# Compression of cached rows: one float32 product against rounded products on halves of TensorE's array

**Profiler page.** One profiled execution on the slowest core, in us unless ns is written; L12 is line 12 of the kernel. 1 busy time (PEld: TensorE's weight loads), 2 busy tenths in 40 slices (PEclk: granted clock), 3 DMA queues, 4 the chain that ended last, 5 costly groups with the idle time before them and its releaser, 6 DMA issues. The chain is left out here.

```text
span 1757.9 us, 32955 instructions
## 1 busy us (share of the span) xinstructions
PE 1673.5 (95%) x11975; PEld 1435.2 (82%) x11975; DVE 1147.0 (65%) x2535; ACT 781.6 (44%) x1652; POOL 426.6 (24%) x546
## 2 busy tenths in 40 slices
PE   6999999999998989988878999999999999999999
PEld 5999999788886856555546877999999999977887
DVE  6632248776676745565354368887778788687885
ACT  6322453777775535445334234322322232365342
POOL 1321111776664643343341001000000000040000
PEclk9999999999999999999998999999999999999999
DMA  6623111121001366566674231322222332593343
GB/s 164 106 98 115 47 43 26 28 50 27 18 12 37 88 250 199 168 210 230 210 258 173 73 99 64 115 91 97 90 90 94 107 113 84 175 383 96 93 120 108
DMA packets 158859, 204.25 MB, mean 116 GB/s; under 512 B 55110, under 2 KB 109423, under 8 KB 158674
## 3 DMA queue, kind: packets, MB, share of 16 engines
q1 hardware_dynamic: 136058, 121.66, 23.3%
q0 software_dynamic: 22368, 80.46, 13.2%
q10 hardware_dynamic: 312, 0.52, 0.1%
HBM read 164.69 MB, written 37.90 MB: 115 GB/s over the span
## 5 line engine op out<-in xcount | busy, mean ns | idle before, releaser
L3073 PE MATMUL banks<-u_sum,w_sum 128*128 128x264 f32 x2904 | 358.1, 284 | 2.7 <-DVE w_sum L3104 2.7
L3073 PEld LDWEIGHTS banks<-u_sum,w_sum 128*128 128x128 f32 x2904 | 355.0, 189 | 4.4 <-DVE w_sum L3104 4.3
L494 PE MATMUL banks<-u_parts_mix,w_in_parts 128*128 128x352 f32 x1440 | 248.2, 329 | 3.4 <-DVE u_parts_mix L877 3.4
L494 PEld LDWEIGHTS banks<-u_parts_mix,w_in_parts 128*128 128x128 f32 x1440 | 232.0, 189 | 8.5 <-DVE u_parts_mix L877 3.8
L2177 ACT ACTIVATE turned<-banks 128x512 f32<-128x512 f32 (+1 forms) x136 | 78.7, 587 | 144.7 <-PE banks L2040 116.7
L2052 PE MATMUL banks<-turned,cmp_w 128*128 128x512 f32 x256 | 133.8, 605 | 6.7 <-DVE turned L2179 3.7
L3412 PE MATMUL banks<-wd_hi,gd_hi 128*128 128x512 f32 x308 | 120.2, 390 | 1.4 <-DVE gd_lo L3443 1.0
L3412 PE MATMUL banks<-wd_lo,gd_hi 128*128 128x512 f32 x308 | 120.0, 390 | 0.0
L2040 PEld LDWEIGHTS banks<-consts,rows_grouped 128*128 128x128 f32 x512 | 64.4, 144 | 68.0 <-issue 59.8
L3412 PE MATMUL banks<-wd_hi,gd_lo 128*128 128x512 f32 x308 | 119.9, 389 | 0.0
L3300 POOL DMA_DIRECT2D rest_whole<-g_rest x1 | 0.6, 594 | 466.6 <-issue 466.6
(11 more groups left out here) (474 smaller groups left out, 3440.6 us busy)
## 6 DMA issues: line engine op xcount, KB each, us to landing
gd_whole<-g_sums SPq DMA_DIRECT2D x77, 256.0 KB, 2.7
g_sums<-silu_gate SPq DMA_DIRECT2D x55, 256.0 KB, 2.1
w_gate_raw<-in_w_gate SPq DMA_DIRECT2D x11, 1024.0 KB, 5.5
w_up_raw<-in_w_up SPq DMA_DIRECT2D x11, 1024.0 KB, 5.3
w<-in_w_down POOLq DMA_DIRECT2D x33, 256.0 KB, 19.2
w_in_raw<-in_w_in SPq DMA_DIRECT2D x29, 256.0 KB, 3.4
g_sums<-s SPq DMA_DIRECT2D x22, 256.0 KB, 2.3
x_tile<-in_x_prompt SPq DMA_DIRECT2D x8, 512.0 KB, 4.5
```

The costliest lines, as they stand in the source:

```text
L494: mm = nc.tensor.matmul(bank[:, 0:PIECE], w[:, pb, :], u[:, pa, k, tokens(p)], start=(k == 0 and (pa, pb) == TERMS[0]), stop=(k == KT - 1 ...
L3073: mm = nc.tensor.matmul(bank(tg, i), wp[side, p][:, a, k, :], m.u[tg, i, b][:, k, :], start=(k == 0 and (a, b) == TERMS[0]), stop=(k == kh ...
```

**Timings so far.**

| what | value |
|---|---|
| time, median of 3 runs | 1761.43 us (1761.41 to 1762.59) |
| profiled execution: its time, its span | 1759.75 us, 1757.9 us |
| busy: TensorE, its weight loads | 1673.5 us (95%), 1435.2 us (82%) |
| busy: VectorE, ScalarE, GpSimd | 1147.0 us, 781.6 us, 426.6 us |
| ScalarE's and VectorE's copy of a fill, mean | 587 ns and 691 ns |
| granted TensorE clock, mean | 0.988 of full |
| the compression's product (L2052), first and last start | 631.1 us and 854.1 us |
| TensorE busy, from 657 to 722 us | 65.0 of 65 us, at clock 1.00 |
| DMA engines' busy share, 631 to 644 and 683 to 696 us | 0.96 and 0.65 |

**Computes.**

```python
def compress(rows, pe, w1, w2):
    B, L = rows.shape[:2]
    n_sub = L // CMP_STRIDE
    n_part = CMP_BLOCK // CMP_STRIDE
    n_blk = n_sub - n_part + 1
    sub = rows[:, :n_sub * CMP_STRIDE].reshape(B, n_sub, CMP_STRIDE, ATT_KV_HEADS, HEAD_DIM)
    u = jnp.einsum('bnsgd,jsdh->bjngh', sub, w1.reshape(n_part, CMP_STRIDE, HEAD_DIM, CMP_HIDDEN))
    pre = jnp.einsum('sd,sdh->h', pe, w1)
    for j in range(n_part):
        pre = pre + u[:, j, j:j + n_blk]
    return jnp.einsum('bngh,hd->bngd', jax.nn.silu(pre), w2)
```

**Modification.**

- Chunks are no longer regrouped. A transpose takes one token of a chunk, both heads, so a transposed tile has head 0 in rows 0 to 63 and head 1 in rows 64 to 127; a fill is two tokens.
- Every compression fill is copied by ScalarE, rounded to the fast format (the high part); VectorE subtracts it from the PSUM bank (the low part). Weights are split in the same way, in 8 pieces during the first fills.
- A product is three rounded terms (high by high, high by low, low by high) for each of two tokens and each of two heads: 12 products of 64 rows by 256 columns, where the two heads stand on the two row halves of the array and write to two PSUM banks.
- Shift, addition and projection come one fill later; the value weights are loaded at the start of this stage, not in the one before; ring slots come free on the transposes, not on the regrouping. The window's values are loaded after the last unit; banks and buffers are reassigned.

```diff
     sb = Region(nc, m.work_end, m.mix_start)
     w = m.cmp = Buffers()
-    w.w1 = sb("cmp_w1", [P, 2, 8, 2, CHID])
+    w.raw = sb("cmp_w1_k", [P, CSTRIDE, 2, CHID])
+    w.low = nc.alloc_sbuf_tensor_at("cmp_w1_k_lo", [P, CSTRIDE, 2, CHID], F32R, offset=m.work_end)
     return w
+
+
+def load_cmp_weights(sp, io, raw, kv, loaded):
+
+    for j in range(2):
+        for half in range(2):
+            sp.dma_start(raw[64 * half:64 * half + 64, :, j, :],
+                         io.cmp_w1[0, kv, CSTRIDE * j:CSTRIDE * (j + 1), :, :].rearrange("t d h -> d t h")).then_inc(loaded, 16)
...
-                for kv in range(2):
-                    for j in range(2):
-                        src = io.cmp_w1[0, kv, 16 * j:16 * (j + 1), :, :].rearrange("(q s) d h -> (s d) q h", s=2)
-                        sp.dma_start(w.w1[:, kv, :, j, :], src).then_inc(s.cmp_loaded, 16)
+                load_cmp_weights(sp, io, w.raw, 0, s.cmp_loaded)
...
+    project_at = {at["comp", u, 7] + (6 if u == 9 else 5): u for u in range(16)}
...
+    cmp_bank = lambda u, g: m.bank[((0, 1), (6, 7))[u % 2][g]]
...
-            return order[f][2] % 2 == 1 or order[f][2] == 4
+            return True
...
+                load_cmp_weights(sp, io, w.raw_v, 1, s.w1_in)
...
-                            pool.wait_ge(s.grouped, 4 * hb + 2 * h + sh + 1)
+                            pool.wait_ge(s.turned, at["comp", hb, 4 * h + 3] + 1)
...
-                        G = 2 * u + q // 4
-                        pe.wait_ge(s.grouped, 2 * G + 2)
-                        pieces = [(w.xr[:, G % 2, h, g * 512 + (q % 4) * P:g * 512 + (q % 4 + 1) * P], P)
-                                  for g in range(NG) for h in range(2)]
+                        if q % 4 == 0:
+                            for h in range(2):
+                                chunk_here(pe, ("comp", u, q // 4, h))
+                        pieces = [(ring(("comp", u, q // 4, h))[:, (2 * (q % 4) + t) * P:(2 * (q % 4) + t + 1) * P], P)
+                                  for t in range(2) for h in range(2)]
...
                 def compress(f, u, q):
                     copied(pe, f)
+                    if u < 2 and q % 2 == 0:
+                        pe.wait_ge(s.w1_lo, 4 * u + q // 2 + 1)
                     if q == 0:
-                        if u == 11:
+                        if u == 12:
                             pe.wait_ge(s.w_taken, 1)
-                        elif u == 12:
                             pe.wait_ge(s.s_taken, 4)
                         elif u >= 2:
                             pe.wait_ge(s.added, 2 * u - 2)
-                    mm = nc.tensor.matmul(m.bank[u % 2][:, :], m.cmp.w1[:, u % 2, q, :, :].rearrange("p j h -> p (j h)"),
-                                          w.fill[:, f % SLOTS, :], start=(q == 0), stop=(q == 7))
+                    hi, lo = w.fill_hi[:, f % SLOTS, :], w.fill_lo[:, cmp_number[f] % LOWS, :]
+                    for t in range(2):
+                        for i, (weights, x) in enumerate(((w.w1_hi, hi), (w.w1_hi, lo), (w.w1_lo, hi))):
+                            for g in range(NG):
+                                rows = slice(64 * g, 64 * g + 64)
+                                mm = nc.tensor.matmul(cmp_bank(u, g)[:, 0:256], weights(u % 2, 2 * q + t)[rows, :],
+                                                      x[rows, 256 * t:256 * t + 256], start=(q == 0 and t == 0 and i == 0),
+                                                      stop=(q == 7 and t == 1 and i == 2))
                     mm.then_inc(s.used, 1)
...
-                    if f - 4 in LAST:
-                        project(LAST[f - 4])
...
+                    if f in project_at:
+                        project(project_at[f])
...
+                def w1_hi(piece):
+                    if piece == 4:
+                        act.wait_ge(s.w1_in, 16 * 4)
+                    kv, tokens = piece // 4, slice(4 * (piece % 4), 4 * (piece % 4) + 4)
+                    hi = w.hi_v[:, tokens, :, :] if kv else w.hi_k[piece // 2][:, 4 * (piece % 2):4 * (piece % 2) + 4, :, :]
+                    raw = w.raw_v if kv else m.cmp.raw
+                    nc.scalar.activation(hi, raw[:, tokens, :, :], ACT.Copy).then_inc(s.w1_hi, 1)
+
+                w1_hi(0)
...
-                    if f - 2 in LAST:
-                        shift(LAST[f - 2])
+                    if f % 2 == 0 and f // 2 + 1 < 8:
+                        w1_hi(f // 2 + 1)
+                    if f == 15:
+                        ssd_roots()
                     if f - 3 in LAST:
-                        hidden(LAST[f - 3])
+                        shift(LAST[f - 3])
+                    if f - 4 in LAST:
+                        hidden(LAST[f - 4])
...
-                def group(G, h):
-                    u, sh = divmod(G, 2)
-                    chunk = ("comp", u, sh, h)
-                    chunk_here(dve, chunk)
-                    if G >= 2:
-                        dve.wait_ge(s.turned, at["comp", (G - 2) // 2, 4 * (G % 2) + 3] + 1)
-                    nc.vector.tensor_copy(w.xr[:, G % 2, h, :].rearrange("p (g s d) -> p g s d", g=NG, s=8),
-                                          ring(chunk).rearrange("p (s g d) -> p g s d", g=NG, s=8)
-                                          ).then_inc(s.grouped, 1)
+                def low_part(f):
+                    n = cmp_number[f]
+                    dve.wait_ge(s.copied_a, copies_before[f])
+                    if n >= LOWS:
+                        used(dve, "comp", (n - LOWS) // 8, (n - LOWS) % 8)
+                    nc.vector.tensor_tensor(w.fill_lo[:, n % LOWS, :], m.bank[3 + f % 3][:, :], w.fill_hi[:, f % SLOTS, :].bitcast(F32),
+                                            ALU.subtract).then_inc(s.split, 1)
+
+                def w1_lo(piece):
+                    dve.wait_ge(s.w1_hi, piece + 1)
+                    kv, tokens = piece // 4, slice(4 * (piece % 4), 4 * (piece % 4) + 4)
+                    hi = w.hi_v[:, tokens, :, :] if kv else w.hi_k[piece // 2][:, 4 * (piece % 2):4 * (piece % 2) + 4, :, :]
+                    raw, low = (w.raw_v, w.low_v) if kv else (m.cmp.raw, m.cmp.low)
+                    nc.vector.tensor_tensor(low[:, tokens, :, :], raw[:, tokens, :, :], hi.bitcast(F32), ALU.subtract
+                                            ).then_inc(s.w1_lo, 1)
...
-                for G in range(2):
-                    for h in range(2):
-                        group(G, h)
+                w1_lo(0)
                 for f in range(n_fills + 2):
                     for k in range(W_SPLIT_EARLY):
                         if f == at["weights", 1, 5 + 2 * k]:
                             w_out_lo(k)
                     if f < n_fills and not ACT_FILLS[f]:
                         copy(dve, f)
-                    if f + 4 in first_of and first_of[f + 4] >= 2:
-                        group(first_of[f + 4], 0)
-                    if f + 3 in first_of and first_of[f + 3] >= 2:
-                        group(first_of[f + 3], 1)
-                    if f - 2 in LAST:
-                        add(LAST[f - 2])
+                    if f in cmp_number:
+                        low_part(f)
+                    if f % 2 == 0 and f // 2 + 1 < 8:
+                        w1_lo(f // 2 + 1)
+                    if f - 3 in LAST:
+                        add(LAST[f - 3])
```

More of the change, by code:

```diff
@@ L1850 @@
 SSD_STORES = 16 * (4 * DB // 2 + 4)
-SLOTS = 8
+SLOTS, LOWS = 8, 4
 HW_ = CSTRIDE * DKV // 2
@@ L1905, in sample_attention @@
     LAST = {at["comp", u, 7]: u for u in range(16)}
+    project_at = {at["comp", u, 7] + (6 if u == 9 else 5): u for u in range(16)}
     END = [at["comp", 8 * hb + 7, 7] for hb in range(2)]
     LAST_OF_FOURTH = at["comp", 3, 7]
-    first_of = {at["comp", u, 4 * sh]: 2 * u + sh for u in range(16) for sh in range(2)}
+    cmp_number = {at["comp", u, q]: 8 * u + q for u in range(16) for q in range(8)}
+    cmp_bank = lambda u, g: m.bank[((0, 1), (6, 7))[u % 2][g]]
+    out_bank = lambda hb, other: m.bank[((0, 1), (7, 6))[hb][other]]
     n_fills = len(order)
@@ L1922, in sample_attention @@
     copies_before = [sum(1 for x in ACT_FILLS[:f + 1] if x == ACT_FILLS[f]) for f in range(n_fills)]
-    with stage(nc, "zeroed q_placed turned copied_v copied_a used grouped w2_in win_k_in win_v_in shifted added hidden_done projected "
+    with stage(nc, "zeroed q_placed turned copied_v copied_a split used w1_in w1_hi w1_lo imp_taken w2_in win_k_in win_v_in shifted added hidden_done projected "
                    "taken squared k_sums k_rstd k_normed c_scored c_ready c_exp c_weights imp_done masked "
@@ L1928, in copied @@
         def copied(engine, f):
-            engine.wait_ge(s.copied_a if ACT_FILLS[f] else s.copied_v, copies_before[f])
+            if f in cmp_number:
+                engine.wait_ge(s.split, cmp_number[f] + 1)
+            else:
+                engine.wait_ge(s.copied_a if ACT_FILLS[f] else s.copied_v, copies_before[f])
```

(110 more changed lines are left out.)

**Estimate beforehand.** TensorE bounds the compression stretch: 0.43 us transposes, 0.72 us products and 0.24 us shape change make 1.39 us a fill, 0.09 us more, about 12 us over 128 fills, plus zero to 3 us at the start: 1775 us, 1747 to 1803.

**Outcome.**

| what | before | after |
|---|---|---|
| time, median | 1761.42 us (1758.2 to 1762.59, 4 runs) | 1787.49 us (1775.4 to 1790.45, 4 runs) |
| profiled execution's span | 1757.9 us | 1785.2 us |
| mean granted clock | 0.988 | 0.988 |
| TensorE busy | 1673.5 us | 1698.9 us |

The account below looks back on a forecast made before the run.

Parts of the forecast that it names:

- TensorE sets the pace there; 0.01 us per fill is 1.3 us of the kernel: Compression stretch: TensorE runs without gaps at 1.30 us a fill over 128 fills, and the ScalarE and VectorE copies fit beside it.
- Six pairs of products in 0.72 us, if the halves overlap: Compression fill: twelve rounded products of 256 columns run as six side-by-side pairs, about 0.12 us each, saving 0.15 us per fill.
- The change of shape costs 0.24 us, as with the products on quarters: Compression fill: gaps between transposes and row-half products, 0.10 us ahead of the products and 0.14 us behind them.
- Regrouping and low part are hidden behind TensorE: Compression stretch: dropping the regrouping and adding VectorE's low part, about 0.69 us, leave TensorE's pace unchanged.
- The start costs zero to 3 us: Stage start: regrouping goes, weight splitting comes, and the second weight array loads beside the gathers; together zero to 3 us.
- The way to a faster kernel: halves that change shape without a gap, 1.15 us a fill: Compression fills: row halves change shape without a gap, giving about 1742 us; chance of a faster kernel 0.29.

**Why the prediction was right, and where its sum fell short.**

The main cause is the change of the array's shape. Twice in every compression fill TensorE goes between float32 transposes on the whole array and products on its row halves, and this costs 0.34 us per fill, 44 us for 128 fills; the products themselves became 0.16 us per fill faster, 20 us in all. The difference is the 24 us by which the kernel got slower. With products of all 128 rows and the same columns, which add the two heads together and so compute something else, a fill took 1.15 us instead of 1.49 us and the kernel 1752.9 us, 0.55% below the kernel before; with the way to the halves and back made twice in 120 of the 128 fills, such a fill took 1.84 us and the kernel 1840.5 us, part of it at half clock.

- *TensorE sets the pace there; 0.01 us per fill is 1.3 us of the kernel.* It held: a fill went from 1.30 to 1.49 us, 0.19 us or 24 us for 128, and the stage grew by 23.6 us, 22.9 of them TensorE's busy time.
- *Six pairs of products in 0.72 us, if the halves overlap.* They do overlap: the two products of the first pair start 3 or 4 ns apart, and behind the first pair both end within 0.28 us, the time of one, and the pairs follow at 0.12 us. The Trainium skill, "TensorEngine Tiling (Array Packing)", section Key Properties, says that different tiles can load weights and multiply in parallel; the trace agrees in these pairs.
- *The change of shape costs 0.24 us, as with the products on quarters.* Right in kind, too small in size, and this is the term that failed: it measured 0.34 us. The gap ahead of the products was 0.15 us, not 0.10 us: the 0.10 us had been read from the first fill of the stretch with quarters, where the array came from whole products; the fills behind it show 0.16 us, in the trace of before too. The second pair follows the first after 0.22 us instead of 0.12 us, with the first pair's weights loading only when the pair starts and not ahead of it; that is 0.10 us more. The gap behind the products is 0.09 us; together 0.19 us, where the quarters had shown 0.14 us. The missing 0.10 us are 13 us for 128 fills, and the forecast of 1775 us missed 1787.5 us by 12.5 us. That the two agree so closely is in part luck: the start, below, was also set too low, and shorter waits later in the stage took about as much back. The Trainium skill, "TensorEngine Tiling (Array Packing)", section Key Properties, says "Changing tiling mode (not just tile) drains the TensorE"; the trace agrees in that transposes start 0.21 us behind the last pair on halves and 0.12 us behind the last product on full rows. How the price divides between such a drain and the late weight load no run shows.
- *Regrouping and low part are hidden behind TensorE.* They are: VectorE waits 76.9 us in all for the rounded copies ahead of its low parts, and TensorE's idle time in the stage is 40 us in both kernels.
- *The start costs zero to 3 us.* The load of the value weights held TensorE back 5.5 us, and the two fills behind it took 2.63 and 2.24 us instead of 1.49 us, with the clock at half. Without that load the kernel took 1780.9 us; so it costs about 4 to 7 us, which the intervals of the ratio to the kernel before (1.0093 to 1.0138 without it, 1.009 to 1.0186 with it) don't tell from none. TensorE's total idle time in the stage did not grow by it, since it waits less in later stretches.
- *The way to a faster kernel: halves that change shape without a gap, 1.15 us a fill.* The halves do have the gap. That pace is real where the shape stays: full rows took 1.15 us a fill, though the kernel came to 1752.9 us and not to 1742 us, at least in part since its products waited 21.4 us for low parts, against 10.4 us with halves.

**What to carry to other kernels.**

Products on parts of the array pay only where one visit saves more than the change of shape costs. Count how often the array goes between shapes, and set that price (0.34 us here for the halves and back, of float32 transposes and rounded products) against what one visit saves (0.16 us here). Read the price from starts, and from a fill in the middle of such a stretch, not from its first and not from busy time: the gap is hidden in the records' tails, and TensorE showed 99% busy from 660 to 735 us. If the work can be given all 128 rows with the same columns, the shape need not change at all. The kernel before had such rows, by VectorE's regrouping; rounded products on them were not tried.

**What the runs showed of the hardware.**

- Behind a change from whole-array transposes to row halves, the weight load of the first pair starts 0.20 us behind the last transpose, together with the pair; the second pair's weights load 0.12 us ahead of it. On full rows the first load starts with the last transpose. The first pair's two products still start 3 or 4 ns apart, and the second pair follows after 0.22 us, against 0.12 us between the other pairs (116 fills at full clock).
- A change of number format alone, from float32 transposes to rounded products on full rows, left no gap: transposes, first product and the way back took 1.15 us with six products, which is 0.43 us and six times 0.12 us.
- In the changed kernel the granted clock fell to half (0.50) at about 651 us, toward the end of TensorE's wait of 5.5 us, and came back at about 658 us, some 6 us after TensorE went on. In the kernel with two changes of shape per fill it fell at 644.5 us, 2 us after an idle gap of 1.1 us and ahead of the wait for the load, and came back only at about 699 us, although TensorE's records showed no idle time from 660 to 700 us. Why it stayed low there was not tried.
